# The convolution's middle block gets a tile of its own, and its way back goes to half of the array's columns

## Chip, core and metric
The kernel runs on one core of a Trainium2 chip, as one launch. The metric is the device time of that core in microseconds (us), the median of the runs. The engines are TensorE (PE: its matmuls; its weight loads stand apart as PEld), VectorE (DVE), ScalarE (ACT), GpSimd (POOL) and SyncE (SP), which issues the loads of the weights.

## What is computed
Two transformer blocks over 256 tokens and 1024 channels, one after the other. The change is in the second block's first layer ("even"), of which this part matters:

```python
def even_layer(x, ...):
    h = rms_norm_2(x, g_pre)
    p = h @ w_in
    a_val, a_gate, z_a, q, k, v, o, z_b, gates = split_cols(p, EVEN_SIZES)
    u = a_val * jax.nn.sigmoid(a_gate)
    u = depthwise_conv_centred(u, conv_w, conv_b)       # 31 taps, per channel, padded with 15 on both sides
    u = jax.nn.silu(group_layer_norm(u, gn_g, gn_b, A_GROUPS))
    y_a = u * jax.nn.silu(z_a)
    ...                                                 # an mLSTM of 4 heads on q, k, v gives y_b
    y = jnp.concatenate([y_a, y_b], axis=-1) @ w_out
    return x + rms_norm_2(y, g_post)
```

Everything is float32.

## The kernel before
Most of the work is products of activations (256 tokens, as two tiles of 128 rows, t = 0 and 1) with weight matrices, in chunks of 512 columns. A chunk comes in units of 128x1024 values. SP loads a unit into one of 4 buffers `raw` (L485), as soon as DVE is through with the buffer's last unit. ACT rounds it into `whi` (L605; 5 buffers; it waits until PE has used the unit 5 before), DVE takes the difference into `wlo` (L422), and PE multiplies three times: whi with a_hi, wlo with a_hi, whi with a_lo (L1737 to L1739). ACT and DVE run their instructions in the order in which the code has them; `pump(c)` in their code stands for all units up to that of chunk c (on ACT some units ahead). PE's order is written out by hand: a small piece of other work stands between products to find its inputs ready. Small pieces write into four PSUM banks `aux`, taken in the order of the list AUX: `take(key)` waits until the bank's last user is freed, `give` signals that it is filled, and the reader frees it.

The convolution is done in the frequency domain, per half n of the 1024 channels (512 channels each). The 256 tokens are cut into three overlapping blocks b of a 128-point circular convolution:

- `gate_values(n)` on DVE makes u in the tile AV (L1371) and counts up `u_gated`, once per token tile.
- `transformed(n)` on PE (L2057 to L2064) multiplies the transform matrix FT with AV. Block 0 reads token tile 0, block 2 reads token tile 1, and block 1 reads some rows of both, so it needs two matmuls that accumulate: four matmuls of 128x128 weights and 512 columns. It waits for both token tiles.
- `spectra_out(n)` on ACT (L863) copies the three spectra to SBUF, to `spectrum(b, 0)`: two in SOB and one in junk.
- `swap_halves(n)` on POOL (L555) issues two DMAs per block, which exchange the upper and lower 64 partitions into `spectrum(b, 1)`.
- `filtered(n)` on DVE (L1379, L1382) multiplies with the filter's spectrum WS and adds.
- `convolved(n)` on PE (L2066 to L2072) multiplies back with FI: each token tile takes outputs from two blocks (tile 0 from blocks 0 and 1, tile 1 from blocks 1 and 2), again four matmuls, accumulated in two banks.
- `conv_rows(n)` on DVE (L1391) adds the convolution's bias and writes AV; group statistics follow.

On PE `transformed(0)` stands between the products ea1 and eb1, `convolved(0)` behind the first unit of eq, `transformed(1)` behind eq and in front of ek, `convolved(1)` behind ev0 and the transposes of k, in front of ev1. Behind `convolved(0)` eight transposes of a 4-row tile follow (L2086), into `mcol`; DVE copies that, and ACT waits for it in front of the mLSTM's decay weights DW (L877, L880), four heads with a unit copy behind each.

Half of the array's columns is used in one place already: L1988, in the first block's gated attention, where 64 rows of a result are written to partitions 0 to 63 or 64 to 127 of a bank, by 128x64 weights (`QD`), behind full matmuls of L1980. For token tile 0 only one of the two halves is written, for token tile 1 both.

The ACT copies at L801 to L803 work on 64 partitions.

Of the kernel before, what the change touches and what calls it, by code (L numbers as in the profile page):

```python
# [21 lines left out]
ACT = mybir.ActivationFunctionType  # L22
AX = mybir.AxisListType
P = 128
TOK = 256
# [6 lines left out]
POOL_CHUNKS = ()  # L32
POOL_UNITS = (1, 2, 3)
STAGES = 3


TWO_PI = (6.28125, 0.0019350051879882812, 2.0 * math.pi - 6.28125 - 0.0019350051879882812)
# [22 lines left out]
def program(nc, A, out):  # L60

    ctx = ExitStack()
    with ctx:
        def sb(name, shape, dt=F32, c=ctx):
            return c.enter_context(nc.sbuf_tensor(name, shape, dt))
# [3 lines left out]
        def sem(name):  # L69
            if name not in sems:  # L70
                sems[name] = ctx.enter_context(nc.semaphore(name))
            return sems[name]
# [95 lines left out]
        AUX += split_keys("ym", 4) + split_keys("yg", 8) + split_keys("mix", 8) + split_keys("n2", 8)  # L168
        if STAGES >= 2:
            AUX += [("ws", n) for n in range(2)] + split_keys("en", 8) + [("gat", 0), ("gat", 1)]  # L170
            AUX += [("fx", 0, b) for b in range(3)] + [("cvT", 0, t) for t in range(NT)] + [("mcol",)]
            AUX += [("fx", 1, b) for b in range(3)]
            AUX += [("eqT", w, j) for w in range(2) for j in range(2)] + [("cvT", 1, t) for t in range(NT)]
            AUX += [("kq", h) for h in range(4)]
            AUX += [("num", h, d, t) for h in range(4) for d in range(2) for t in range(2)]
            AUX += split_keys("eh", 8) + split_keys("ea", 8)
# [90 lines left out]
        if STAGES >= 2:  # L267
            AV = sb("AV", [P, NT, D], c=c3)
            EQK = sb("EQK", [P, 2, NT, 512], c=c3)
            EQT = sb("EQT", [P, 2, 4, TOK], c=c3)  # L270
            EV = sb("EV", [P, NT, 4, 258], c=c3)
            ETMP = sb("ETMP", [P, NT, 512], c=c3)
            gng, gnb = sb("gng", [P, D], c=c3), sb("gnb", [P, D], c=c3)
            WS = sb("WS", [P, 2, D], c=c3)
            SOB = sb("SOB", [P, NT, D], c=c3)
            EZB = sb("EZB", [P, NT, 256], c=c3)
            gates = sb("gates", [P, NT, 2, 2, 4], c=c3)
            gbias = sb("gbias", [P, 16], c=c3)
            rone = sb("rone", [4, 2, TOK], c=c3)
            mcol = sb("mcol", [P, 2, 2, NT, 4], c=c3)  # L280
            den = sb("den", [P, 4, 2, NT], c=c3)
            est = sb("est", [P, NT, 4], c=c3)
            bst, bag = sb("bst", [P, 16, 6], c=c3), sb("bag", [P, 16, 2], c=c3)
            FT = sb("FT", [P, 4, 2 * P], c=c3)
            FI = sb("FI", [P, 4, P], c=c3)
            cvb = sb("cvb", [P, D], c=c3)
            c3w = ExitStack()
            DW = sb("DW", [P, 4, 2, 384], c=c3w)
            c3w.close()
            e_hi, e_lo = sb("e_hi", [P, 4, TOK], F32R, c=c3), sb("e_lo", [P, 4, TOK], F32R, c=c3)  # L290
            MB = flat(EQT[:, :, :, :]).rearrange("p (h d t) -> p h d t", h=4, d=2)
            HM = flat(EQK[:, :, :, :]).rearrange("p (t n) -> p t n", t=NT)
            SZA = flat(EQT[:, :, :, :]).rearrange("p (t n) -> p t n", t=NT)
            post_g = flat(EV[:, 0])[:, 0:D]
            YTMP = AV
            wcv_in = SOB[0:31, 0]
            FW = SOB[0:31, 1, 0:256]


            STEP, PAD = 98, 15  # L300
            F_ROWS = ((0, 0, PAD, P - PAD), (0, STEP - PAD, 0, PAD + P - STEP),
                      (1, 0, PAD + P - STEP, STEP - PAD), (1, 2 * STEP - PAD - P, 0, 2 * P - 2 * STEP + PAD))
            I_COLS = ((0, 0, STEP), (STEP, 0, P - STEP), (0, P - STEP, 2 * STEP - P), (2 * STEP - P, 0, TOK - 2 * STEP))
            FROM = (((0, 0),), ((0, 1), (1, 2)), ((1, 3),))
            INTO = (((0, 0), (1, 1)), ((1, 2), (2, 3)))

            def spectrum(b, w):
                return SOB[:, b, 512 * w:512 * w + 512] if b < 2 else junk[:, 512 * w:512 * w + 512]

            BLOCKS = ((0, 0, 0, 0, 256), (0, 1, 256, 128, 128), (1, 0, 0, 0, 128), (1, 1, 128, 0, 256))  # L310
            RF, RX = XN[0:4, 0, 0:512].rearrange("p (d t) -> p d t", d=2), XN[0:4, 0, 512:1024].rearrange("p (d t) -> p d t", d=2)
            RG, RM = XN[0:4, 1, 0:512].rearrange("p (d t) -> p d t", d=2), XN[0:4, 1, 512:1024].rearrange("p (d t) -> p d t", d=2)
# [182 lines left out]
        def _(pool):  # L495
# [30 lines left out]
            if STAGES >= 2:  # L526
# [3 lines left out]
                pool.dma_start(wcv_in, A["even_conv_w_2"][0]).then_inc(sem("wcv_in"), 16)  # L530
                rows = A["dft_s"].rearrange("n (a c) -> n a c", a=2)
                pool.dma_start(FW.rearrange("p (a c) -> p a c", a=2), rows[0:31, :, 0:P]).then_inc(sem("wcv_in"), 16)
                for j, (_, p0, r0, n) in enumerate(F_ROWS):
                    pool.dma_start(FT[p0:p0 + n, j].rearrange("p (a c) -> p a c", a=2), rows[r0:r0 + n, :, 0:P]).then_inc(sem("ft_in"), 16)
                odd = A["dft_s"].rearrange("(f two) (a c) -> f two a c", two=2, a=2)
                for j, (p0, m0, n) in enumerate(I_COLS):
# [11 lines left out]
                pool.dma_start(gng[:, :], A["even_gn_g_2"][0].partition_broadcast(P)).then_inc(sem("gn_in"), 16)  # L548
                pool.dma_start(gnb[:, :], A["even_gn_b_2"][0].partition_broadcast(P)).then_inc(sem("gn_in"), 16)
                def swap_halves(n):  # L550
                    for b in range(3):
                        aux_done(pool, ("fx", n, b))
                        for a in range(2):
                            own, other = slice(64 * a, 64 * a + 64), slice(64 - 64 * a, 128 - 64 * a)
                            pool.dma_start(spectrum(b, 1)[other], spectrum(b, 0)[own]).then_inc(sem(f"swapped{b}"), 16)  # L555
# [30 lines left out]
        def _(act):  # L586
# [218 lines left out]
            if STAGES >= 2:  # L805
# [44 lines left out]
                for t in range(NT):  # L850
                    copy_out("eb0", ETMP[:, t], t, ACT.Sigmoid, rms(2, t))
                pump("ea1")
                for t in range(NT):
                    copy_out("ea1", AV[:, t, 512:1024], t, scale=rms(2, t))

                def spectra_out(n):
                    if n == 1:
                        aux_done(act, ("cvT", 0, 0))
                        aux_done(act, ("cvT", 0, 1))
                    for b in range(3):  # L860
                        key = ("fx", n, b)
                        aux_wait(act, key)
                        aux_free(act.activation(spectrum(b, 0), bank(key)[:, :], ACT.Copy), key)  # L863
# [11 lines left out]
                for h in range(4):  # L875
                    for d, st, o, a, n in BLOCKS:
                        ins = act.activation(DW[:, h, d, o:o + n], MB[:, h, d, a:a + n], ACT.Relu,  # L877
                                             bias=mcol[:, 0, d, st, h:h + 1])
                    chain(ins)
                    act.activation(flat(DW[:, h]), flat(DW[:, h]), ACT.Exp, scale=-1.0).then_inc(sem("dw_exp"), 1)  # L880
                    pump("eq", h + 1)
                for t in range(NT):
                    copy_out("eq", EQK[:, 0, t], t, scale=rms(2, t))
                spectra_out(1)
# [214 lines left out]
        def _(dve):  # L1099
# [229 lines left out]
            if STAGES >= 2:  # L1329
# [43 lines left out]
                def filtered(n):  # L1373
                    cs = slice(512 * n, 512 * n + 512)
                    dve.wait_ge(sem("ws_in"), 64)
                    for b in range(3):
                        dve.wait_ge(sem(f"swapped{b}"), 32 * (n + 1))
                        for w in range(2):
                            ins = dve.tensor_tensor(spectrum(b, w), spectrum(b, w), WS[:, w, cs], ALU.mult)  # L1379
                    chain(ins)  # L1380
                    for b in range(3):
                        dve.tensor_tensor(spectrum(b, 0), spectrum(b, 0), spectrum(b, 1), ALU.add  # L1382
                                          ).then_inc(sem("filtered"), 1)
# [326 lines left out]
        def _(pe):  # L1710
# [98 lines left out]
            def give(ins, key):  # L1809
                ins.then_inc(sem(f"aux_ready{PLACE[key] % 4}"), 1)  # L1810
# [229 lines left out]
            if STAGES >= 2:  # L2040
# [14 lines left out]
                product("ea1")  # L2055

                def transformed(n):  # L2057
                    pe.wait_ge(sem("u_gated"), 2 * n + 2)
                    for i in range(3):
                        b = take(("fx", n, i))  # L2060
                        for t, j in FROM[i]:
                            ins = pe.matmul(b[:, :], FT[:, j, 1::2], AV[:, t, 512 * n:512 * n + 512],  # L2062
                                            start=j != 2, stop=j != 1)
                        give(ins, ("fx", n, i))  # L2064

                def convolved(n):  # L2066
                    pe.wait_ge(sem("filtered"), 3 * n + 3)
                    for t in range(NT):
                        b = take(("cvT", n, t))
                        for i, j in INTO[t]:  # L2070
                            ins = pe.matmul(b[:, :], FI[:, j], spectrum(i, 0), start=j % 2 == 0, stop=j % 2 == 1)  # L2071
                        give(ins, ("cvT", n, t))  # L2072

                pe.wait_ge(sem("ft_in"), 64)
                transformed(0)
                product("eb1")
                product("eq", 0, 1)
# [252 lines left out]
```

## Time and profile before

| | us |
|---|---|
| median of 3 runs (lowest to highest) | 830.42 (830.38 to 831.22) |
| the profiled execution's own time | 830.54 |
| its span in the profile | 828.80 |
| PE busy | 819.8 (99%) |
| PE weight loads busy | 700.3 (84%) |
| DVE busy | 507.0 (61%) |
| ACT busy | 476.4 (57%) |
| POOL busy | 42.7 (5%) |

The span is the time from the first to the last instruction of the program in the trace. PE's busy time is close to the span in every one of the 40 slices of the page, and the granted TensorE clock stands at 9 tenths or more in all of them. A matmul's record shows a modelled end that overlaps the next one's start, so what a matmul costs is read from start to start, or from a piece of the chain that ended last, where overlaps are gone. A float32 matmul of the program is two records.

### The profile page before, as it was taken

The numbers are of one execution on the slowest core, as the hardware profiler recorded it, in microseconds if no ns is written. First come the engines' busy times: TensorE is split into PE (matmuls) and PEld (weight loads), VectorE is DVE, ScalarE is ACT, GpSimd is POOL, SyncE is SP. The second block draws the span as 40 slices with busy tenths as digits, with TensorE's granted clock in tenths as the row PEclk, the third lists the DMA queues.
The fourth block names the chain that finished last, engine by engine and source line by source line (L and its number), as shares of the span: only waits on it lengthen the run. The fifth ranks groups of instructions, "written<-read, shape, count | busy, mean of one in ns | idle before, by whom it ended". The sixth has DMA issues, their size and how long they took to land.

```text
span 828.8 us, 11521 instructions
## 1 busy us (share of the span) xinstructions
PE 819.8 (99%) x4424; PEld 700.3 (84%) x4424; DVE 507.0 (61%) x761; ACT 476.4 (57%) x755; POOL 42.7 (5%) x76
## 2 busy tenths in 40 slices
PE   9999999999999999999999999999999999999997
PEld 7888987888889999888788777788888898898986
DVE  5756742656676666635356675957574567668553
ACT  6558645654356555534446649437963578656642
POOL 2000000000000000520100102000000010000000
PEclk9999999999999999999999999999999999999999
DMA  7774443556456555677567567445465556376121
GB/s 261 259 226 125 130 127 102 179 175 204 154 180 201 178 177 182 192 213 236 158 210 237 156 196 214 154 128 170 136 226 180 163 162 222 92 211 214 39 81 72
DMA packets 84710, 143.40 MB, mean 173 GB/s; under 512 B 9381, under 2 KB 22888, under 8 KB 84528
## 3 DMA queue, kind: packets, MB, share of 16 engines
q1 hardware_dynamic: 80720, 134.37, 51.8%
q0 software_dynamic: 3872, 8.28, 3.5%
q8 instruction: 36, 0.59, 0.3%
q14 instruction: 18, 0.15, 0.1%
q10 hardware_dynamic: 64, 0.02, 0.0%
HBM read 139.44 MB, written 1.07 MB: 170 GB/s over the span
## 4 chain that ended last, share of the span: by engine, by line
PE 98%; DVE 1%; ACT 0%; issue 0%; DVEq 0%; POOL 0%; POOLq 0%; ACTq 0%
PE acc L1737 24%; PE acc L1738 24%; PE acc L1739 24%; PE acc L1793 4%; PE acc L1790 4%; PE acc L1792 4%; PE aux L1826 2%; PE aux L2131 1%; PE aux L2247 1%; PE aux L2071 1%; PE aux L2062 1%; PE aux L1940 1%; PE acc L1768 1%; PE acc L1767 1%; PE acc L1764 1%; PE aux L1980 0%
## 5 line engine op out<-in xcount | busy, mean ns | idle before, releaser
L422 DVE TENSOR_TENSOR wlo<-raw,whi 128x1024 fp32r<-128x1024 f32 (+4 forms) x258 | 303.3, 1198 | 191.3 <-ACT whi L605 189.4
L605 ACT ACTIVATE whi<-raw 128x1024 fp32r<-128x1024 f32 (+4 forms) x258 | 263.6, 1041 | 199.7 <-PE acc L1739 120.7
L1737 PE MATMUL acc<-whi,a_hi 128*128 128x512 f32 (+4 forms) x592 | 226.2, 382 | 0.7 <-issue 0.4
L1739 PE MATMUL acc<-whi,a_lo 128*128 128x512 f32 (+4 forms) x592 | 221.9, 375 | 0.0
L1738 PE MATMUL acc<-wlo,a_hi 128*128 128x512 f32 (+4 forms) x592 | 221.8, 375 | 0.0
L1737 PEld LDWEIGHTS acc<-whi,a_hi 128*128 128x128 f32 x592 | 111.3, 188 | 23.4 <-issue 3.9
L1739 PEld LDWEIGHTS acc<-whi,a_lo 128*128 128x128 f32 x592 | 111.3, 188 | 19.6
L1738 PEld LDWEIGHTS acc<-wlo,a_hi 128*128 128x128 f32 x592 | 111.4, 188 | 19.3 <-issue 0.7
L1737 PE MATMUL acc<-whi,b_hi 128*128 128x512 f32 x214 | 84.1, 393 | 0.0
L1739 PE MATMUL acc<-whi,b_lo 128*128 128x512 f32 x214 | 83.4, 390 | 0.0
L1738 PE MATMUL acc<-wlo,b_hi 128*128 128x512 f32 x214 | 83.3, 389 | 0.0
L1790 PE MATMUL acc<-a_hi,whi 128*128 128x256 f32 x256 | 72.5, 283 | 0.0
L1793 PE MATMUL acc<-a_hi,wlo 128*128 128x256 f32 x256 | 72.4, 283 | 0.0
L1792 PE MATMUL acc<-a_lo,whi 128*128 128x256 f32 x256 | 72.4, 283 | 0.0
L1792 PEld LDWEIGHTS acc<-a_lo,whi 128*128 128x128 f32 x256 | 49.1, 192 | 0.0
L1790 PEld LDWEIGHTS acc<-a_hi,whi 128*128 128x128 f32 x256 | 49.1, 192 | 0.0
L1793 PEld LDWEIGHTS acc<-a_hi,wlo 128*128 128x128 f32 x256 | 49.1, 192 | 0.0
L1739 PEld LDWEIGHTS acc<-whi,b_lo 128*128 128x128 f32 x214 | 40.2, 188 | 8.5
L1738 PEld LDWEIGHTS acc<-wlo,b_hi 128*128 128x128 f32 x214 | 40.2, 188 | 8.0
L1737 PEld LDWEIGHTS acc<-whi,b_hi 128*128 128x128 f32 x214 | 40.2, 188 | 8.0
L1737 PE MATMUL acc<-whi,u_hi 128*128 128x512 f32 x80 | 31.7, 396 | 0.0
L1738 PE MATMUL acc<-wlo,u_hi 128*128 128x512 f32 x80 | 31.5, 394 | 0.0
(382 smaller groups left out, 913.4 us busy)
## 6 DMA issues: line engine op xcount, KB each, us to landing
raw<-in_even_w_in SPq DMA_DIRECT2D x54, 512.0 KB, 4.5
raw<-in_w_in SPq DMA_DIRECT2D x49, 512.0 KB, 4.1
raw<-in_w_up SPq DMA_DIRECT2D x32, 512.0 KB, 4.5
raw<-in_w_down SPq DMA_DIRECT2D x32, 512.0 KB, 4.4
raw<-in_even_w_out SPq DMA_DIRECT2D x16, 512.0 KB, 4.1
raw<-in_odd_w_in SPq DMA_DIRECT2D x16, 512.0 KB, 4.6
raw<-in_odd_w_out SPq DMA_DIRECT2D x12, 512.0 KB, 4.4
raw<-in_w_branch_gla SPq DMA_DIRECT2D x8, 512.0 KB, 3.5
```

Source lines behind the costliest of these rows:

```text
L422: return e.tensor_tensor(w_view(wlo[u % SPLIT], u), w_view(raw[u % RAW], u), w_view(whi[u % SPLIT], u).bitcast(F32), ALU.subtract)
L605: act.activation(w_view(whi[u % SPLIT], u), w_view(raw[u % RAW], u), ACT.Copy).then_inc(sem("hi_done"), 1)
L1737: pe.matmul(acc_of(c, t), ah[:, ts], hi[:, k], start=first, stop=False)
L1738: pe.matmul(acc_of(c, t), ah[:, ts], lo[:, k], start=False, stop=False)
L1739: ins = pe.matmul(acc_of(c, t), al[:, ts], hi[:, k], start=False, stop=last)
L1764: ins = pe.matmul(o, hi[:, k, cs], ah, start=k == 0, stop=False)
L1767: pe.matmul(o, hi[:, k, cs], al, start=False, stop=False)
L1768: ins = pe.matmul(o, lo[:, k, cs], ah, start=False, stop=k == nk - 1)
L1790: pe.matmul(o, hi[:, k, cs], ah, start=k0 + k == 0 and m % 2 == 0, stop=False, skip_group_check=True)
L1792: pe.matmul(o, hi[:, k, cs], al, start=False, stop=False, skip_group_check=True)
L1793: ins = pe.matmul(o, lo[:, k, cs], ah, start=False, stop=k0 + k == 7, skip_group_check=True)
L1826: ins = pe.transpose(b[:, TOK * i + P * t:TOK * i + P * t + P], src(2 * j + i, t), ident[:, :])
```

## The change
The middle block's rows (tokens 64 to 191) are put together in a tile of their own, AVM, by two ACT copies of 64 partitions and 512 elements for each half n: the lower half of AVM from the upper partitions of token tile 0, its upper half from the lower partitions of token tile 1. They stand in ACT's order behind the unit copies of ea1 (n = 0), and behind the first head's unit copy in the DW loop (n = 1). With that each block is one matmul; the blocks are done in the order 0, 2, 1 on PE, ACT, POOL and DVE. PE waits for the middle rows in front of block 1, and for one token tile only in front of blocks 0 and 2. The blocks are placed anew, so that of block 1 exactly the last 32 tokens of tile 0 and the first 32 of tile 1 are used. On the way back the two full matmuls come first (blocks 0 and 2, for token tiles 0 and 1), and then block 1 with 64 of FI's columns each: to partitions 64 to 127 of tile 0's bank and to partitions 0 to 63 of tile 1's bank. Both banks are taken before and given after. FT has 3 parts instead of 4, loaded by 3 DMAs instead of 4.

```diff
+BLOCK_ORDER = (0, 2, 1)
...
-            FT = sb("FT", [P, 4, 2 * P], c=c3)
+            FT = sb("FT", [P, 3, 2 * P], c=c3)
+            AVM = sb("AVM", [P, 512], c=c3)
...
-            I_COLS = ((0, 0, STEP), (STEP, 0, P - STEP), (0, P - STEP, 2 * STEP - P), (2 * STEP - P, 0, TOK - 2 * STEP))
-            FROM = (((0, 0),), ((0, 1), (1, 2)), ((1, 3),))
-            INTO = (((0, 0), (1, 1)), ((1, 2), (2, 3)))
+            PAD, MIDDLE = 15, 64
+            FULL = P - PAD
+            F_ROWS = ((0, PAD, FULL), (0, 0, P), (PAD, 0, FULL))
+            I_COLS = ((0, 0, 96), (96, 17, 32), (0, 49, 32), (32, 2, 96))
+
+            def block_rows(b, n):
+                return AVM[:, :] if b == 1 else AV[:, b // 2, 512 * n:512 * n + 512]
...
                 def swap_halves(n):
-                    for b in range(3):
+                    for b in BLOCK_ORDER:
...
+                def middle_rows(n):
+                    cs = slice(512 * n, 512 * n + 512)
+                    if n == 1:
+                        aux_wait(act, ("fx", 0, 1))
+                    for t, own, other in ((0, slice(0, 64), slice(64, P)), (1, slice(64, P), slice(0, 64))):
+                        act.wait_ge(sem("u_gated"), 2 * n + t + 1)
+                        act.activation(block_rows(1, n)[own], AV[other, t, cs], ACT.Copy).then_inc(sem("u_middle"), 1)
+
+                middle_rows(0)
                 for t in range(NT):
                     copy_out("ea1", AV[:, t, 512:1024], t, scale=rms(2, t))
...
                     pump("eq", h + 1)
+                    if h == 0:
+                        middle_rows(1)
...
                 def transformed(n):
-                    pe.wait_ge(sem("u_gated"), 2 * n + 2)
-                    for i in range(3):
-                        b = take(("fx", n, i))
-                        for t, j in FROM[i]:
-                            ins = pe.matmul(b[:, :], FT[:, j, 1::2], AV[:, t, 512 * n:512 * n + 512],
-                                            start=j != 2, stop=j != 1)
-                        give(ins, ("fx", n, i))
+                    for b in BLOCK_ORDER:
+                        dst = take(("fx", n, b))
+                        if b == 1:
+                            pe.wait_ge(sem("u_middle"), 2 * n + 2)
+                        else:
+                            pe.wait_ge(sem("u_gated"), 2 * n + b // 2 + 1)
+                        give(pe.matmul(dst[:, :], FT[:, b, 1::2], block_rows(b, n), start=True, stop=True), ("fx", n, b))
 
                 def convolved(n):
                     pe.wait_ge(sem("filtered"), 3 * n + 3)
-                    for t in range(NT):
-                        b = take(("cvT", n, t))
-                        for i, j in INTO[t]:
-                            ins = pe.matmul(b[:, :], FI[:, j], spectrum(i, 0), start=j % 2 == 0, stop=j % 2 == 1)
-                        give(ins, ("cvT", n, t))
+                    dst = [take(("cvT", n, t)) for t in range(NT)]
+                    for t in range(NT):
+                        pe.matmul(dst[t][:, :], FI[:, 3 * t], spectrum(2 * t, 0), start=True, stop=False,
+                                  skip_group_check=True)
+                    ins = [pe.matmul(dst[t][c:c + 64, :], FI[:, 1 + t, c:c + 64], spectrum(1, 0), start=False, stop=True,
+                                     skip_group_check=True) for t, c in ((0, 64), (1, 0))]
+                    for t in range(NT):
+                        give(ins[t], ("cvT", n, t))
```

`filtered` on DVE, `spectra_out` on ACT and the list AUX take the blocks in the same new order.

## Rows read from the trace of the kernel before

**Rows 1.** The page, busy time of each engine, share of the span, instructions.

```profile
PE 819.8 (99%) x4424; PEld 700.3 (84%) x4424; DVE 507.0 (61%) x761; ACT 476.4 (57%) x755; POOL 42.7 (5%) x76
```

**Rows 2.** The page, the chain that ended last, by engine.

```profile
PE 98%; DVE 1%; ACT 0%; issue 0%; DVEq 0%; POOL 0%; POOLq 0%; ACTq 0%
```

**Rows 3.** The chain in order of time, first transform: start us, us, what.

```profile
470.10 3.43 PE aux L2062 x8
473.53 0.23 PE acc L1737
```

**Rows 4.** The chain in order of time, the first way back and behind it.

```profile
487.17 3.43 PE aux L2071 x8
490.60 0.59 PE aux L2086 x8
491.19 0.43 PE acc L1737
491.62 0.23 PE acc L1738
```

**Rows 5.** The chain in order of time, the second way back.

```profile
526.58 3.44 PE aux L2071 x8
530.02 0.24 PE acc L1737
```

**Rows 6.** The chain in order of time, full array (L1980) and half columns (L1988).

```profile
133.89 0.86 PE aux L1980 x4
134.75 1.01 PE aux L1988 x4
135.76 1.06 PE aux L1980 x4
...
140.96 1.01 PE aux L1988 x8
141.97 0.43 PE acc L1737
```

**Rows 7.** Groups of ACT on 64 partitions: busy us, mean ns, idle before.

```profile
L801 ACT ACTIVATE WS<-aux 64x512 f32<-64x512 f32 x2 | 1.2, 592 | 5.0 <-PE aux L2032 5.0
```

**Rows 8.** ACT's timeline: start us, us, instruction, idle before and its releaser.

```profile
467.48 1.06 ACT L605 ACTIVATE whi<-raw 128x1024 fp32r<-128x1024 f32 x1 [0.82 <-PE acc L1739]
...
491.51 1.28 ACT L594 ACT_TABLE_LOAD   x1 [6.29 <-DVE mcol L1475]
...
495.19 1.04 ACT L605 ACTIVATE whi<-raw 128x1024 fp32r<-128x1024 f32 x1
...
511.53 1.06 ACT L605 ACTIVATE whi<-raw 128x1024 fp32r<-128x1024 f32 x1 [0.21 <-DMA raw<-in_even_w_in]
```

**Rows 9.** PE's timeline: first transform, way back, second transform, last unit of ev0.

```profile
469.94 3.59 PE L2062 MATMUL aux<-AV,FT 128*128 128x512 f32 x8
...
487.00 2.74 PE L2071 MATMUL aux<-SOB,FI 128*128 128x512 f32 x6
...
499.42 3.59 PE L2062 MATMUL aux<-AV,FT 128*128 128x512 f32 x8
...
522.82 0.39 PE L1737 MATMUL acc<-whi,a_hi 128*128 128x512 f32 x1
```

**Rows 10.** DVE's timeline around the filtering and the unit behind it.

```profile
484.53 0.68 DVE L1382 TENSOR_TENSOR junk<-junk 128x512 f32<-128x512 f32 x1
...
490.64 0.69 DVE L1391 TENSOR_TENSOR AV<-aux,cvb 128x512 f32<-128x512 f32 x1 [0.95 <-PE aux L2071]
...
509.45 3.50 DVE L422 TENSOR_TENSOR wlo<-raw,whi 128x1024 fp32r<-128x1024 f32 x3 [2.34 <-ACT whi L605]
...
518.41 1.22 DVE L422 TENSOR_TENSOR wlo<-raw,whi 128x1024 fp32r<-128x1024 f32 x1
```

**Rows 11.** The chain in order of time, before the product at 588 us.

```profile
587.57 0.39 issue
```

More of the change, by code:

```diff
@@ L170, in program @@
             AUX += [("ws", n) for n in range(2)] + split_keys("en", 8) + [("gat", 0), ("gat", 1)]
-            AUX += [("fx", 0, b) for b in range(3)] + [("cvT", 0, t) for t in range(NT)] + [("mcol",)]
-            AUX += [("fx", 1, b) for b in range(3)]
+            AUX += [("fx", 0, b) for b in BLOCK_ORDER] + [("cvT", 0, t) for t in range(NT)] + [("mcol",)]
+            AUX += [("fx", 1, b) for b in BLOCK_ORDER]
             AUX += [("eqT", w, j) for w in range(2) for j in range(2)] + [("cvT", 1, t) for t in range(NT)]
@@ L297, in program @@
             FW = SOB[0:31, 1, 0:256]
-            STEP, PAD = 98, 15
-            F_ROWS = ((0, 0, PAD, P - PAD), (0, STEP - PAD, 0, PAD + P - STEP),
-                      (1, 0, PAD + P - STEP, STEP - PAD), (1, 2 * STEP - PAD - P, 0, 2 * P - 2 * STEP + PAD))
-            I_COLS = ((0, 0, STEP), (STEP, 0, P - STEP), (0, P - STEP, 2 * STEP - P), (2 * STEP - P, 0, TOK - 2 * STEP))
-            FROM = (((0, 0),), ((0, 1), (1, 2)), ((1, 3),))
-            INTO = (((0, 0), (1, 1)), ((1, 2), (2, 3)))
+            PAD, MIDDLE = 15, 64
[4 more added lines that the diff above has]
+                return AVM[:, :] if b == 1 else AV[:, b // 2, 512 * n:512 * n + 512]
             def spectrum(b, w):
@@ L532, in _ @@
                 pool.dma_start(FW.rearrange("p (a c) -> p a c", a=2), rows[0:31, :, 0:P]).then_inc(sem("wcv_in"), 16)
-                for j, (_, p0, r0, n) in enumerate(F_ROWS):
+                for j, (p0, r0, n) in enumerate(F_ROWS):
                     pool.dma_start(FT[p0:p0 + n, j].rearrange("p (a c) -> p a c", a=2), rows[r0:r0 + n, :, 0:P]).then_inc(sem("ft_in"), 16)
@@ L859, in spectra_out @@
                         aux_done(act, ("cvT", 0, 1))
-                    for b in range(3):
+                    for b in BLOCK_ORDER:
                         key = ("fx", n, b)
@@ L1375, in filtered @@
                     dve.wait_ge(sem("ws_in"), 64)
-                    for b in range(3):
+                    for b in BLOCK_ORDER:
                         dve.wait_ge(sem(f"swapped{b}"), 32 * (n + 1))
@@ L2057, in transformed @@
                 def transformed(n):
-                    pe.wait_ge(sem("u_gated"), 2 * n + 2)
-                    for i in range(3):
-                        b = take(("fx", n, i))
-                        for t, j in FROM[i]:
-                            ins = pe.matmul(b[:, :], FT[:, j, 1::2], AV[:, t, 512 * n:512 * n + 512],
-                                            start=j != 2, stop=j != 1)
-                        give(ins, ("fx", n, i))
+                    for b in BLOCK_ORDER:
+                        dst = take(("fx", n, b))
[4 more added lines that the diff above has]
+                        give(pe.matmul(dst[:, :], FT[:, b, 1::2], block_rows(b, n), start=True, stop=True), ("fx", n, b))
                 def convolved(n):
                     pe.wait_ge(sem("filtered"), 3 * n + 3)
+                    dst = [take(("cvT", n, t)) for t in range(NT)]
                     for t in range(NT):
-                        b = take(("cvT", n, t))
-                        for i, j in INTO[t]:
-                            ins = pe.matmul(b[:, :], FI[:, j], spectrum(i, 0), start=j % 2 == 0, stop=j % 2 == 1)
-                        give(ins, ("cvT", n, t))
-                pe.wait_ge(sem("ft_in"), 64)
+                        pe.matmul(dst[t][:, :], FI[:, 3 * t], spectrum(2 * t, 0), start=True, stop=False,
[4 more added lines that the diff above has]
+                        give(ins[t], ("cvT", n, t))
+                pe.wait_ge(sem("ft_in"), 48)
                 transformed(0)
```

## The prediction

> **What bounds the kernel now.** I read the busy times first: TensorE (PE) is busy for 819.8 of 828.8 us, ScalarE (ACT) for 476.4 [rows 1]. The chain of work that ended last is PE for 98% [rows 2]. So a piece of PE work that goes is worth its full length, as long as the engines that feed PE keep up, and work put on ACT, VectorE (DVE) or GpSimd costs nothing until it makes PE wait. Then I read the chain in order of time around the convolution, since its pieces are priced by start-to-start time; the 592 ns of one record include a pipeline end that overlaps its successor.
>
> Each float32 matmul of the program stands as two records. The transform of one half of the columns is 8 records in 3.43 us [rows 3], so one record costs 0.429 us of PE and one program matmul 0.858. The way back is again 8 records in 3.43 us [rows 4] and 3.44 [rows 5].
>
> **Transform.** Four matmuls per half become three: two records fewer, 2 x 0.429 = 0.858 us per half, 1.716 in both halves. All of it lies on PE's path. I bound it by 0 (if the new wait on the copies ate it) and by 1.72; the copies below are early, so I take 1.716.
>
> **Way back.** It was four full matmuls per half. Now it is two full ones (4 records) and two of 64 columns, one on each half of the array's columns. Nearest rows: L1988, 128x64 weights in the same two column positions, float32, 256 elements. With one position alone, 4 records took 1.01 us; with both positions, 8 records also took 1.01 us [rows 6]. So the two positions run fully side by side, pass by pass, although the program issues them one matmul after the other. The pair thus costs 2 slots of 0.429, not 4: again 0.858 less per half.
>
> Changing between the full array and the half columns has a price, in the same rows. A full 4-record piece that follows full work takes 0.86 us, or 0.215 a slot; the 4 slots on half columns take 1.01, so entering costs 0.15. A full piece behind them takes 1.06 instead of 0.86, and a first product matmul 0.43 instead of 0.23 or 0.24: leaving costs 0.20 [rows 3, 5, 6]. Both were read at 256 elements. They look like a drain and an uncovered weight load, which don't grow with the moving size, so I use them at 512 unchanged, between 0 and twice their size.
>
> In the second half both are paid: 0.858 - 0.15 - 0.20 = 0.51 us gained. In the first half the small transposes of the gate columns (L2086, 4 rows) follow. They pay an entry and an exit already: eight of them take 0.59 and the next product matmul 0.43 [rows 4]. Leaving the half columns and entering them is one change, so only the 0.15 is new: 0.858 - 0.15 = 0.71.
>
> Sum: 1.716 + 0.71 + 0.51 = 2.94 us less PE work. The bounds of the way back are -0.50 in all (pair not side by side, all switches paid) and +1.72 (switches free).
>
> **The copies to the new tile.** Four ACT copies of 64x512. Such a copy took 592 ns at L801 [rows 7]; there input and output sat on the same partitions, here they are 64 apart. Between 0.4 and 1.2 us each; I take 0.59, the row's own. In the first half they stand behind a weight-unit copy that ends at 467.48 + 1.06 = 468.54 [rows 8], so they end near 469.75. PE reaches the middle block, now last of the three, at 469.94 + 4 x 0.43 = 471.66 [rows 9], so 1.9 us of margin. The first spectrum still comes at the same moment, ahead of it the two copies of ea1 move by under 1 us into idle time of ACT, and the bank that they free is wanted only by eq. In the second half the copies stand behind the unit copy of 495.19 [rows 8] and end near 496.5 at the latest; PE wants them at 499.42 - 1.57 (what it is ahead by then) + 1.72 = 499.57 [rows 9]. What is queued behind either wait on ACT are copies of this kind, and neither wait lasts, since gating on DVE is done before.
>
> **Order, loads, queues.** Block order 0, 2, 1 has the first spectrum and so the first swap by POOL at the old time, the others up to 0.9 us sooner. The same 12 swaps are issued. One load of the transform matrix and a quarter of its zeroing go, both long before their use. SP's queue gains nothing. The two results of the way back are now given together. In the first half PE starts it at 487.00 - 0.86 = 486.14 [rows 9]. DVE ended the filtering at 484.53 + 0.68 = 485.21 [rows 10], which leaves 0.9 us. The last record starts at 486.14 + 4 x 0.429 + 0.15 + 0.429 = 488.43 and ends at 489.02; DVE's second addition starts at 489.7 instead of 490.64 [rows 10]. So what hangs on it comes 0.9 us sooner, ACT's table load of 491.51 [rows 8] among it.
>
> **What is late next.** From that table load ACT has no idle time before 0.21 us at 511.53 [rows 8], and DVE waits for ACT at 509.45 and is then busy through the second filtering until the low part of the unit at 518.41, which ends at 519.63 [rows 10]. PE takes that unit (the last of ev0) at 522.82 [rows 9]: 3.19 us of slack. After the change PE is there 0.86 + 0.71 + 0.86 = 2.43 us sooner. The ACT-DVE chain moves by -0.9 (its start) + 2 x 0.59 (the second pair of copies, inside it) = +0.28. Slack left: 3.19 - 2.43 - 0.28 = 0.48 us. That is the tightest place, and PE just passes. Further on the stages start from PE's own ends, so they move along; the existing wait of 0.39 us at 587.57 [rows 11] hangs on an ACT chain that starts behind PE's numerators and stays as it is.
>
> Profiled execution: 830.54 us, span 828.80. Less 2.94: 827.60, span 825.86. The median of the runs is 830.42, hence 827.5.
>
> **Rivals.**
> A. *The feed takes part back.* The 0.48 us above is small against its parts. If each copy costs 0.7 to 1.0 instead of 0.59, or the loads land later, PE waits for that unit's low part by 0 to 0.8 us. For it: ACT has no idle time there. Against it: a row of the same shape. Time 827.7 to 828.3, I take 828.0.
> B. *Two columns in strict order.* Each matmul is two passes, and if the second position may not start before the first position's second pass, a pair takes 3 slots: 0.43 more per half, total 2.94 - 0.86 = 2.08, time 828.3. Against it: 8 records in 1.01 us [rows 6]; at 3-of-4 overlap they would have taken 5 slots, 1.22. The Trainium skill speaks for this one: "TensorE: Matmul & The Clock Gate", Part 3 (Packing small matmuls), says that matmuls keep program order in start and end. By that rule the time is 828.3; the trace disagrees with its plain reading here, since the second position's passes took no time of their own.
> C. *The pair is not side by side.* The change then doesn't do what it says: two different PSUM banks are written at once here, while L1988 wrote one. The way back loses 0.50, the transform keeps 1.72: 1.22 less, 829.2, no measurable change.
> D. *Slower.* The ACT copies between partition halves, of which no row stands in the trace. Place: the second pair, inside the idle-free ACT stretch in front of the unit above. With c for one copy, PE waits 2(c - 0.59) - 0.48 us; the whole gain is gone at c = 0.59 + (0.48 + 2.94)/2 = 2.3 us, and the kernel is slower by 0.2% from c = 3.1, four to five times the row. At c = 3.5 the time is 832. Nothing in the profile speaks for that size but that it isn't measured.
>
> **Chances.** Forecast 0.66 (own range 827.0 to 827.9), A 0.15, B 0.06, C 0.06, D 0.03, the remaining 0.04 for transfers or placement of data moving things either way. 0.2% of 830.4 is 1.66 us, about what a measurement can tell from no change: faster means under 828.8. The forecast, A and B are, with a little of the rest: 0.88. No change: C and what is left, 0.08. Slower: 0.04. The range for 8 in 10 covers the forecast, A and B: 826.8 to 828.5.
>
> **What the profile after would show.** Transform pieces of 6 records in 2.57 us in the chain, at both places. Way back: 4 full records in 1.72, then 4 records of 128x64 in about 1.01; 2.72 together. Wrong if the 64-column records start 0.43 us apart (B or C). First product matmul behind the second way back at 0.43. L801-like copies near 0.59 us; if DVE's low part of the first unit behind the second filtering ends later than 519.95, A. No wait of PE for the new copies. If all these hold and the end still moves by less than 2.3 us, a stage after 530 us isn't tied to PE as I claim. If PE's slot for a 64-column pass is longer than 0.43, the sum is wrong by that times 4.

## The result: faster by about 2 us, 0.8 less than the sum

| | us |
|---|---|
| kernel before, median of 14 runs (lowest to highest) | 830.75 (830.38 to 831.62) |
| changed kernel, median of 14 runs (lowest to highest) | 828.59 (827.61 to 830.13) |
| ratio, 95% interval | 0.9974 (0.9967 to 0.9981) |
| the profiled execution of the changed kernel: own time, span | 827.61, 825.9 |

The forecast was 827.5, in a range of 826.8 to 828.5, so the median lies 0.09 us above it. Over all four measurements of the changed kernel (41 runs) the median is 828.50, from 827.60 to 831.33. The profiled execution is the fastest of its 14, and in it the sum holds to 0.1 us. The usual execution is 1 us slower. A third of that is no riddle: the forecast started from the median of 3 runs of the kernel before, 830.42, and that of 14 runs is 830.75. 830.75 less 2.94 is 827.81, so 0.78 us are left to explain: the PE terms of the sum are right, and the median is 0.78 us above what they give.

The chain that ended last of the changed kernel, in order of time, at the transforms and ways back (start us, us, what), answers to [rows 3 to 5]:

```profile
470.06 2.58 PE aux L2078 x6
...
486.29 1.72 PE aux L2084 x4
488.01 1.01 PE aux L2086 x4
489.02 0.58 PE aux L2103 x8
489.60 0.43 PE acc L1751
...
498.01 2.57 PE aux L2078 x6
...
524.17 1.72 PE aux L2084 x4
525.89 1.01 PE aux L2086 x4
526.90 0.43 PE acc L1751
```

Each transform piece is 6 records in 2.57 or 2.58 us, 0.86 less. The pair on half columns takes 1.01 us, just as L1988 had it at half the size [rows 6]: 2 x 0.429 + 0.15. The first product behind the second pair shows 0.43, so leaving costs 0.2 again. At the end of the first way back the transposes take 0.58, as before.

ACT's timeline of the changed kernel, the table load and the second pair of copies [rows 8]:

```profile
490.59 1.28 ACT L597 ACT_TABLE_LOAD   x1 [6.24 <-DVE mcol L1489]
...
495.34 1.29 ACT L862 ACTIVATE AVM<-AV 64x512 f32<-64x512 f32 x2
496.65 1.49 ACT L889 ACTIVATE DW<-EQT,mcol 128x256 f32<-128x256 f32 x4
```

and where the kernel before had the second head's DW:

```profile
496.14 1.48 ACT L877 ACTIVATE DW<-EQT,mcol 128x256 f32<-128x256 f32 x4
```

The table load moved by 0.92 us, as worked out. The pair of copies spans 1.29 us. One copy's record is 0.63 us instead of 0.59, the next instruction starts 0.66 behind its start, and another 0.12 is lost in front of the first one. So the pair lengthened the stretch by 1.43 us instead of 1.18: DW of the second head stood at 496.14 and stands at 496.65, though the stretch began 0.92 sooner. The row of 592 ns read PSUM. The trace of the kernel before has a nearer one, also of 512 elements but from SBUF to SBUF, without any shift of partitions:

```profile
L605 ACT ACTIVATE whi<-raw 128x512 fp32r<-128x512 f32 x3 | 1.9, 632 | 3.7 <-DMA raw<-in_w_in 3.0 <-PE acc L1768 0.7
```

Its 632 ns are what the new copies took, so no price for copying 64 partitions away is seen.

DVE's timeline of the changed kernel, the two filterings and the unit behind the second [rows 10]:

```profile
479.73 1.29 DVE L1393 TENSOR_TENSOR SOB<-SOB,WS 128x512 f32<-128x512 f32 x2 [4.25 <-DMA SOB<-SOB]
...
484.96 0.68 DVE L1396 TENSOR_TENSOR junk<-junk 128x512 f32<-128x512 f32 x1
...
515.80 1.29 DVE L1393 TENSOR_TENSOR SOB<-SOB,WS 128x512 f32<-128x512 f32 x2
...
518.94 1.22 DVE L425 TENSOR_TENSOR wlo<-raw,whi 128x1024 fp32r<-128x1024 f32 x1
```

and PE's, where it takes that unit (it stood at 522.82, [rows 9]):

```profile
520.41 0.39 PE L1751 MATMUL acc<-whi,a_hi 128*128 128x512 f32 x1
```

DVE ends the unit at 520.16, PE takes it at 520.41. Of 3.19 us of slack 0.25 are left; the prediction had 0.48. In front of the first way back the filtering ends at 485.64 and PE comes at 486.12: 0.48 left where the prediction had 0.9. PE waits at neither place in this execution. But both are now within the reach of anything that varies. By the prediction's own sign for rival A, a unit that ends later than 519.95, A had already come in: it ended at 520.16.

### The profile page after: what moved, and what is told of

Same layout as the page of the kernel before. It is cut to its first block, busy times and chain, and to the rows that moved or that the text cites. A ratio compares the mean times of both kernels' runs of the same rounds, so it can differ in the third digit from the quotient of the medians.

```text
span 825.9 us, 11522 instructions
## 1 busy us (share of the span) xinstructions
PE 816.9 (99%) x4420; PEld 698.4 (85%) x4420; DVE 506.7 (61%) x761; ACT 478.3 (58%) x759; POOL 42.2 (5%) x75
## 4 chain that ended last, share of the span: by engine, by line
PE 98%; DVE 1%; ACT 0%; issue 0%; DVEq 0%; POOL 0%; POOLq 0%; ACTq 0%
PE acc L1751 24%; PE acc L1752 24%; PE acc L1753 24%; PE acc L1807 4%; PE acc L1806 4%; PE acc L1804 4%; PE aux L1840 2%; PE aux L2148 1%; PE aux L2264 1%; PE aux L1954 1%; PE aux L2078 1%; PE acc L1782 1%; PE acc L1781 1%; PE acc L1778 1%; PE acc L1829 1%; PE aux L1994 0%
```

## Experiments: which wait takes the rest

The rest raises three questions: is it at these two places at all, at which of them, and what makes it vary.

**The changed kernel again, and the second pair of copies on DVE.**

> The changed kernel as it is, once more, for a second profiled execution and as the yardstick of its neighbours. In the first profiled execution every term of the sum held (span 825.9 against 825.86 forecast) and yet the median of 14 runs is 828.59, 1 us over that execution. Theory U: in most executions PE waits for the low part of the last ev0 unit, which in the profiled one was ready only 0.25 us ahead of PE; ACT's own pace is nearly constant, so this needs a late load. Theory S: PE waits in front of the first way back, since the swaps of partition halves land at varying times and only 0.48 us are left between the end of the filtering (485.64) and PE's arrival (486.12). Theory N: the extra time lies in stages that the change does not touch. All expect a median of 828.3 to 828.9. If this profile's execution is a long one, U shows a wait of 0.3 to 1.5 us near 520, S one near 486, N none between 470 and 530.

828.12 us (827.93 to 829.45, 8 runs), ratio 0.9972 (0.9962 to 0.9983). In its profiled execution (828.06, span 826.3) PE is 2.37 us ahead of the kernel before up to the last ev0 unit, and 2.02 us ahead from there on: 0.35 us lost at one place, where the first profile kept its 2.41. The cause stands on DVE:

```profile
514.64 1.28 DVE L1393 TENSOR_TENSOR junk<-junk,WS 128x512 f32<-128x512 f32 x2
516.21 1.29 DVE L1393 TENSOR_TENSOR SOB<-SOB,WS 128x512 f32<-128x512 f32 x2 [0.29 <-DMA SOB<-SOB]
```

DVE waited 0.29 us for the third swap of the second half (its two DMAs are the last of six). U had expected a late load of the unit itself, and that is not seen, though the place is U's.

> The second pair of middle-row copies goes from ACT to DVE, behind the second gating. ACT's idle-free stretch gets 1.3 us shorter and the slack of the last ev0 unit grows from 0.25 to about 1.5 us; the margin in front of the first way back stays 0.48. U: median falls to about 827.7 with a spread as that of the kernel before. S: stays at 828.3 to 828.9. N: stays. No theory expects a change of PE's own work.

```diff
-                    if h == 0:
-                        middle_rows(1)
...
                 gate_values(1)
+                aux_wait(dve, ("fx", 0, 1))
+                dve.wait_ge(sem("u_gated"), 4)
+                for t, own, other in ((0, slice(0, 64), slice(64, P)), (1, slice(64, P), slice(0, 64))):
+                    dve.tensor_copy(block_rows(1, 1)[own], AV[other, t, 512:1024]).then_inc(sem("u_middle"), 1)
                 group_stats(0)
```

828.23 us (827.73 to 829.0, 7 runs), ratio 0.9971 (0.9961 to 0.9982), where the changed kernel on the same chip took 828.12: no gain from 1.3 us less on ACT. Its profiled execution (828.74) lost 0.57 us at the other place. DVE in the first filtering, and the chain behind it:

```profile
480.43 1.29 DVE L1391 TENSOR_TENSOR SOB<-SOB,WS 128x512 f32<-128x512 f32 x2 [4.74 <-DMA SOB<-SOB]
481.64 1.29 DVE L1391 TENSOR_TENSOR junk<-junk,WS 128x512 f32<-128x512 f32 x2
483.52 1.29 DVE L1391 TENSOR_TENSOR SOB<-SOB,WS 128x512 f32<-128x512 f32 x2 [0.59 <-DMA SOB<-SOB]
```

```profile
486.27 0.23 PE acc L1755
486.50 0.35 issue
486.85 1.95 PE aux L2086 x4
```

The way back's 4 full records show 1.95 in place of 1.72, behind 0.35 of waiting. In the second half DVE again waited for the last swap (1.26 us), but now the shorter ACT chain gave it 1.3 us, and PE did not notice. So both S's place and U's exist, and at both it is a swap that comes late.

**The old way back.**

> The middle block's way back uses all 128 columns again (two full matmuls per half in place of the pair of 64 columns), the rest as in the changed kernel. By the terms PE has 0.71 + 0.51 = 1.22 us more work, and the slack of the last ev0 unit is 0.7 larger, that of the first way back unchanged. Profile: 8 records in 3.43 us at both places, span about 827.1. Median: N 829.8; S 829.8; U about 829.2, because the waits near 520 are partly covered by the added work.

```diff
-                    ins = [pe.matmul(dst[t][c:c + 64, :], FI[:, 1 + t, c:c + 64], spectrum(1, 0), ...
+                    ins = [pe.matmul(dst[t][:, :], FI[:, 1 + t], spectrum(1, 0), ...
```

829.57 us (828.74 to 830.18, 11 runs), ratio 0.9984 (0.9975 to 0.9992). Against the changed kernel on the same chip (828.12) that is 1.45 us, more than the 1.22 us of work; the lowest runs, 828.74 and 827.93, are 0.8 apart. The variation of both is too large to check the term to 0.2 us by totals. The pieces in the chain do that better: the middle block's four records take 1.72 us in both halves, in place of 1.01.

**The products that need no swap, done early; and the pair in one column position.**

> The changed kernel a third time, as yardstick and for a third profiled execution. What the last two profiles showed: in one execution PE lost 0.39 us near 520.6, where DVE had waited 0.29 us for the last swap of the second half; in another kernel PE lost 0.57 us in front of the first way back, where DVE had waited 5.3 us for swaps. Theory S (late swaps, in either half): median 828.1 to 828.7, and any time over 827.6 plus its start noise stands at one of these two places. Theory N: at least half of the excess stands elsewhere.

828.42 us (827.60 to 831.33, 12 runs), ratio 0.9975 (0.9966 to 0.9983). The profiled execution (828.78, span 827.0) is the clearest of all. DVE, then the chain that ended last, then PE, then how long the swaps in SOB took to land:

```profile
517.00 1.29 DVE L1393 TENSOR_TENSOR SOB<-SOB,WS 128x512 f32<-128x512 f32 x2 [1.09 <-DMA SOB<-SOB]
```

```profile
518.94 0.69 DVE SOB L1396
519.63 0.60 DVE junk L1396
520.23 1.15 DVE wlo L425
521.37 0.04 issue
521.42 0.50 PE acc L1751
```

```profile
521.42 0.50 PE L1751 MATMUL acc<-whi,a_hi 128*128 128x512 f32 x1 [0.82 <-DVE wlo L425]
```

```profile
DMA to landing us min/median/max: 3.9/4.2/6.0
```

The chain leaves PE for DVE here, goes through the sums, the third pair of products and back to the swap. PE sat idle for 0.82 us and lost 1.12 from start to start.

> DVE does the three products that need no swapped half before it waits for the swaps, into rows of AV and AVM that are free by then, in both halves; three products less stand behind the last landing. The computation is the same. The margin of PE in front of the first way back grows from about 0.5 to about 2.4 us; in the second half a swap may land 2 us later before DVE waits, but the unit behind the filtering keeps its constant 0.25 us. S: median 827.6 to 827.9, spread as before the change. N: 828.1 to 828.7 like the changed kernel. A theory that ACT's copies alone are to blame: as N.

```diff
+                    early = (AV[:, 0, cs], AVM[:, :], AV[:, 1, cs])
+                    for b in BLOCK_ORDER:
+                        aux_done(dve, ("fx", n, b))
+                    for b in BLOCK_ORDER:
+                        dve.tensor_tensor(early[b], spectrum(b, 0), WS[:, 0, cs], ALU.mult)
                     for b in BLOCK_ORDER:
                         dve.wait_ge(sem(f"swapped{b}"), 32 * (n + 1))
-                        for w in range(2):
-                            ins = dve.tensor_tensor(spectrum(b, w), spectrum(b, w), WS[:, w, cs], ALU.mult)
+                        ins = dve.tensor_tensor(spectrum(b, 1), spectrum(b, 1), WS[:, 1, cs], ALU.mult)
...
-                        dve.tensor_tensor(spectrum(b, 0), spectrum(b, 0), spectrum(b, 1), ALU.add
+                        dve.tensor_tensor(spectrum(b, 0), early[b], spectrum(b, 1), ALU.add
```

827.65 us (827.53 to 828.61, 5 runs), ratio 0.9964 (0.9952 to 0.9976). Nothing of PE's work is different, and against the kernel before on the same chip (830.56) it gains 2.91 us, what the sum said; the changed kernel there gained 2.14. In its second filtering three products run before any swap is needed:

```profile
513.35 0.68 DVE L1394 TENSOR_TENSOR AV<-SOB,WS 128x512 f32<-128x512 f32 x1
...
516.45 0.69 DVE L1397 TENSOR_TENSOR SOB<-SOB,WS 128x512 f32<-128x512 f32 x1
```

The product that needs the last swap begins at 516.45 instead of 515.80. The margin that I expected for the first way back (2.4 us) did not come: the swaps there land one by one, DVE waits for each (0.59 and 0.77 us for the second and third), and the filtering ends at 485.13 instead of 485.64, with PE there at 486.08, so the margin is 0.95 us.

> The early products and the second pair of copies on DVE together. Margin 2.4 us in front of the first way back and about 1.5 us for the unit behind the second filtering. S: as the early products alone, or up to 0.2 us less, 827.5 to 827.8. N: 828.1 to 828.7.

827.88 us (827.69 to 828.10, 5 runs), ratio 0.9965 (0.9953 to 0.9977). That is 0.08 us above what S expected, with the narrowest spread of the three kernels on this chip. Its profiled execution shows why more margin helps:

```profile
516.90 0.69 DVE L1395 TENSOR_TENSOR SOB<-SOB,WS 128x512 f32<-128x512 f32 x1 [1.58 <-DMA SOB<-SOB]
```

a wait of 1.58 us for the last swap, and PE lost 0.16 us at that unit (2.13 ahead before it, 1.97 behind).

> Both 64-column matmuls of the way back go to the upper column position (so the outputs of token tile 1 lack the middle block). If the overlap comes from the two positions, as the sum has it, the 4 records take 4 slots, 1.72 + 0.15 = 1.87 us in place of 1.01, at both places, and the span is 1.7 us longer than that of the changed kernel in a like execution. If instead narrow weights are cheaper by themselves, they stay near 1.0.

```diff
-                    ins = [pe.matmul(dst[t][c:c + 64, :], FI[:, 1 + t, c:c + 64], spectrum(1, 0), ...
+                    ins = [pe.matmul(dst[t][64:128, :], FI[:, 1 + t, 64:128], spectrum(1, 0), ...
```

830.50 us in its single run. Token tile 1 lacks the middle block here. The chain at the first way back:

```profile
486.98 1.72 PE aux L2084 x4
488.70 1.88 PE aux L2086 x4
```

1.88 us for the same number of narrow records, against 1.01: the gain comes from the two column positions, not from the narrow weights. Narrow weights alone cost what full ones do, and the 0.15 on top.

**Which half.** The changed kernel a fourth time, and one half's swaps left out, so that its filtered spectrum is another one. (A first form without the first half's swaps gave no time.)

> The changed kernel again, as yardstick on this chip. Four profiled executions so far lost 0.0, 0.39 and 1.15 us in front of the last ev0 unit, each time after a wait of DVE for the third swap of the second half (0, 0.29, 1.09 us). Theory S2: it is mostly the second half's swaps. Theory S1: both halves about alike. Median 828.1 to 828.6 for both.

828.73 us (828.12 to 829.43, 7 runs), ratio 0.9975 (0.9964 to 0.9985). Its profiled execution (829.10) lost 0.68 us at the last ev0 unit. Another 0.75 us of it has nothing to do with the change: PE is that much behind the first profile of the kernel before 20 us from the start already, and stays so up to the convolution. The same is seen in five of the sixteen profiles, by 0.65 to 0.8 us, the second one of the kernel before among them; in the other eleven PE is within 0.3 us there. So a part of theory N holds, for the single execution: both kernels vary by their start. What makes the start vary was not looked for.

> Leaves out the exchange in the second half of the channels instead, in the same manner. S2: 827.6 to 827.8, spread under 0.7 us, and PE takes the last ev0 unit without a wait. S1: about 827.9 to 828.1. If neither half matters (N), both variants stay at the yardstick.

```diff
                 swap_halves(0)
...
-                swap_halves(1)
...
-                        dve.wait_ge(sem(f"swapped{b}"), 32 * (n + 1))
+                        if n == 1:
+                            aux_done(dve, ("fx", n, b))
+                        else:
+                            dve.wait_ge(sem(f"swapped{b}"), 32)
                         for w in range(2):
-                            ins = dve.tensor_tensor(spectrum(b, w), spectrum(b, w), WS[:, w, cs], ALU.mult)
+                            src = spectrum(b, 0) if n == 1 else spectrum(b, 1 - w)
+                            ins = dve.tensor_tensor(spectrum(b, 1 - w), src, WS[:, 1 - w, cs], ALU.mult)
```

827.75 us (827.44 to 827.81, 5 runs), ratio 0.9962 (0.9949 to 0.9974), 2.96 us under the kernel before on the same chip. Without the second half's swaps the excess and most of the variation are gone, as S2 said. The work of PE and the number of DVE's products are the same as in the changed kernel.

> Leaves out the exchange of partition halves in the first half of the channels (six DMAs), whose filtered spectrum is therefore another one; DVE does the same six products and three sums without waiting for a DMA. S2: 828.0 to 828.4, still with some executions over 829. S1: about 827.9, half of the excess gone.

829.87 us (828.63 to 830.19, 11 runs), ratio 0.9985 (0.9976 to 0.9994). Neither theory had this: with the first half's swaps left out, by the same edit for n = 0, the kernel was 1.1 us slower than the changed kernel. The place is again the second half:

```profile
518.15 1.29 DVE L1396 TENSOR_TENSOR SOB<-SOB,WS 128x512 f32<-128x512 f32 x2 [2.16 <-DMA SOB<-SOB]
```

DVE waited 2.16 us for the last swap, the longest wait at this place of all profiles, and PE lost 2.19 us at the unit behind. What the first half's swaps have to do with it is not known.

> The early products once more, for a better interval against the changed kernel: 827.6 to 827.9 under S1 and S2, 0.5 us under the yardstick. In the second half its margin for the third swap is only 0.65 us larger than that of the changed kernel, so single executions over 828.3 remain possible.

827.90 us (827.46 to 828.02, 5 runs), ratio 0.9964 (0.9951 to 0.9976). Both measurements together: 10 runs, median 827.83, one of them over 828.2; of the changed kernel's 41 runs 28 were over 828.2. So this version is about 0.7 us better than the changed kernel, by medians. Against the kernel before on the same chips it gains 2.91 and 2.81 us, the changed kernel 2.14 and 1.98. The intervals of the ratios still overlap (0.9952 to 0.9976 with 0.9966 to 0.9983 on the one chip, 0.9951 to 0.9976 with 0.9964 to 0.9985 on the other).

**Was the late swap there before?**

> The kernel before, unchanged, for a second profile of it. In twelve profiles the last of the six swaps of the second half took 5.5 to 7.1 us to land wherever a 16 KB packet of the instruction queue q8 ran before the landing, and 4.2 to 5.2 where it came behind. Theory P (the late landing was there before the change, hidden by 3.19 us of slack): this kernel shows it too in some executions, with its time unchanged. Theory Q (it comes with the changed kernel): landing within 4.0 to 4.5 us here again.

> A third profile of the kernel before. P: late landing in one of the two, and DVE waits for it while PE does not. Q: 4.0 to 4.5 us in both.

Single runs of 831.38 and 830.38 us. In three profiles of the kernel before, the sixth DMA of the second half (the last of the third swap) landed 4.2, 4.7 and 4.6 us after its issue, the last two a little over the 4.0 to 4.5 of theory Q, and DVE never waited for it.

Twelve profiles are of kernels with the change that issue this DMA. In four of them it landed after 4.5 us (the first profile of the changed kernel), 5.2 (its second), 4.4 (early products, second profile) and 4.8 (the old block order, below). In the other eight it took 5.5 us or more: 6.0 and 5.6 (the changed kernel's third and fourth), 6.2 with the copies on DVE, 5.5 with the early products, 7.1 with both, 6.1 in the same-column kernel, 5.6 with the old way back, 6.9 without the first half's swaps. So theory Q's side has the counts, none of three against eight of twelve, but three profiles are few.

What goes with the late landings is one packet of 16 KB of the instruction queue q8, which takes 0.9 to 1.4 us. The DMA queues of the kernel with both edits from 513 to 515 us, then of the kernel before from 508 to 514.6 us:

```profile
q1 hardware_dynamic: 324, 0.63, 97.0%
q8 instruction: 1, 0.02, 2.9%
q0 software_dynamic: 5, 0.01, 2.4%
```

```profile
q1 hardware_dynamic: 442, 0.87, 48.3%
q0 software_dynamic: 288, 0.79, 46.2%
```

In the first one the q8 packet runs from 513.94 to 514.88, all but a few of the swaps' packets (q0) are through by then, and the next of them starts at 514.87. The same is seen in all eight profiles with the late landing: a packet of the swaps' queue starts 0.01 to 0.02 us before the q8 packet ends. In none of the others does one. In the kernel before, the swaps are done before the packet begins (at 515.35, 515.86 and 515.25). In the eight profiles with a landing of 5.5 us or more, the packet begins 2.1 to 3.4 us before the landing; with the landings of up to 4.8 us it begins behind the landing, in one of them by no more than 0.02 us (515.86 and 515.84). The 5.2 is another matter: the packet began just before the landing (515.92 and 516.19), but the last packet of the swaps had ended by 515.59, so it is not the q8 packet that held them up, and DVE waited 0.29 us all the same. All this is agreement between profiles, not an experiment: a kernel that moves the packet alone wasn't tried.

> The changed kernel with the blocks in the order 0, 1, 2 again on all engines, so that block 2 (in junk) is swapped last, as before the change; everything else as in the changed kernel. If the late landing belongs to the last place in POOL's queue, nothing changes: median 828.2 to 828.7. If it belongs to the middle block being last, median 827.6 to 827.9.

828.40 us (827.88 to 829.05, 7 runs), ratio 0.9971 (0.9960 to 0.9982). That is what the expectation had for the last place in POOL's queue, and not for the middle block being last: the old block order brings nothing back. Its one profile has no late landing (4.8 us) and no loss at the last ev0 unit, and is 0.7 us behind from the start, so it does not show the last place at work.

## Why the prediction missed, by its own steps

- **Transform, 1.716 us less:** right (2.57 or 2.58 for 3.43 in both halves).
- **Way back, 0.71 and 0.51 less:** right. The pair took 1.01, entering 0.15, leaving 0.2, at 512 elements as at 256; leaving into the transposes was free. Rival B, the strict order of passes, would have shown 1.44; the pair with one position alone took 1.88. The records of the pair start two by two, under 0.01 us apart (at 487.94 and at 488.42). The Trainium skill ("TensorE: Matmul & The Clock Gate", Part 3, Packing small matmuls) says that matmuls start and end in program order. The prediction read that pass by pass, as B. The trace bears out the order of the two matmuls, by 0.01 us at both ends, and not that reading.
- **Sum for the profiled execution, 827.60:** measured 827.61. That it came out to 0.01 us is in part luck: the two next terms were mis-sized, and a slack that happened to be there took them up.
- **The copies, 0.59 us each:** mis-sized. 0.63 for a record, and 1.43 us for the second pair on ACT's chain, not 1.18.
- **The order of the filtering:** mis-sized too. The margin in front of the first way back was 0.48, not 0.9: DVE began 0.14 us later, and took 0.29 longer through the filtering than in the kernel before.
- **"That is the tightest place, and PE just passes":** this step failed. The place was right and a slack of 0.48 us was worked out (0.25 measured), but it was read from one execution as if all had it. The chain in front of it holds a DMA whose landing varies by 2.7 us (4.4 to 7.1 in the kernels with the change), and the kernel before had 3.19 us to cover that. In three of the four profiles of the changed kernel PE lost 0.35, 1.12 and 0.68 us at this unit. That is rival A's mechanism, "the feed takes part back", which had 0.15 of chance. A's own reason, costlier copies, was a minor part: taking the second pair off ACT left 828.23. Its other one, transfers that land later, was the main part, though those are the swaps and not the weights: without the second half's swaps the time was 827.75.
- **The starting time, 830.42:** mis-sized by 0.33 us, as the median of 3 runs. From 830.75 the sum gives 827.81, and of the 1.09 us between 827.5 and 828.59 this leaves 0.78 to the waits. Without the second half's swaps the gain was 2.96, with nothing left.
- **The statement on swaps** ("the same 12 swaps are issued") looked only at when they are issued, and not at how much slack was left behind their landing. In the second half the last one is issued 0.54 us later than before, and the slack behind it, between the end of the filtering's chain and PE's use of the unit, shrank from 3.19 us to 0.25.
- **"Further on the stages start from PE's own ends":** right. From 532 us to the end PE keeps its distance to the kernel before within 0.1 us in all but three of the profiles with the change. Those three (copies on DVE, old way back, no swaps in the first half) lose 0.2 to 0.3 us behind 760 us; why was not looked for.
- **Rival D's sum:** at c = 3.5 its own formula gives 827.5 + 5.3 = 832.8, not 832. Nothing hangs on it.
- **Median:** 828.59, range up to 828.5. Rival A's own bound of 0 to 0.8 us on top of 827.81 covers it.

## What to carry over

When work leaves the bounding engine, list every buffer that it consumes with its slack before, subtract what it gains up to there, and look at what stands in front of each small remainder: where a DMA does, the remainder must be larger than the spread of its landings, not than the one landing of the trace. A profiled execution can be the fastest of all; its span is not the median, and three runs are few for a starting time when 0.3 us matter. If a wait on a transfer can't be removed, move work that needs no transfer in front of it: here three products per half gave back 0.7 us.

## What the runs showed of the chip

- Float32 matmuls of 64 columns in two different column positions run side by side, also when each is two passes, at 512 elements and into two banks: 4 records in 1.01 us against 1.88 in one position. A change between full array and half columns costs 0.15 on the way in and 0.2 on the way out.
- ACT copies of 64x512 within SBUF, to partitions 64 away, take 0.63 us, as one of 128x512 within SBUF without a shift does; from PSUM it is 0.59.
- A 16 KB packet of an instruction queue goes with a last swap that lands 1 to 3 us later, in eight of the twelve profiles above, and in each of the eight a swap packet starts as it ends. That it holds the transfer up is the likely reading, not shown by an experiment. Which engine's code it carries, why it comes at varying times, and why it was never early in the kernel before stays open, and so does the slowdown without the first half's swaps.
